# Index keys of the last block beside the preceding one, reordered starts, and a corner product in the triangular inverse

**Profile.** The page is one execution under the profiler, slowest core; times in us unless marked ns, Lnnn a source line. Parts: engine busy times, 40 slices in busy tenths (PEclk is TensorE's granted clock), DMA queues, the critical chain, the costliest instruction groups (busy, mean ns, idle before and its releaser), DMA issues.

```text
span 917.0 us, 16783 instructions
## 1 busy us (share of the span) xinstructions
PE 844.6 (92%) x6500; PEld 512.7 (56%) x6500; DVE 612.2 (67%) x1400; ACT 389.6 (42%) x1226; POOL 247.0 (27%) x254
## 2 busy tenths in 40 slices
PE   4999799999989999999799999986789989989897
PEld 1554434444446666666456666665666566556564
DVE  1344779999999999997566676655565465465432
ACT  3443655776882555554445554531222122022010
POOL 8000000000002465587346521103422222223200
PEclk9999889999999999999789999985899999999999
DMA  5252201030002020001010000043002012011011
GB/s 135 93 198 92 70 7 40 23 116 34 24 30 97 1 91 1 1 1 46 23 48 24 24 25 24 13 150 140 3 1 70 19 53 70 25 48 70 25 47 46
DMA packets 26624, 46.98 MB, mean 51 GB/s; under 512 B 3304, under 2 KB 10768, under 8 KB 26544
## 3 DMA queue, kind: packets, MB, share of 16 engines
q1 hardware_dynamic: 26000, 45.79, 14.7%
q0 software_dynamic: 544, 0.10, 0.3%
HBM read 35.39 MB, written 12.07 MB: 52 GB/s over the span
## 4 chain that ended last, share of the span: by engine, by line
PE 83%; DVE 8%; ACT 5%; issue 3%; DMA 1%; POOL 0%; SPq 0%; DVEq 0%; ACTq 0%
PE ps L1530 18%; PE ps L1758 11%; PE ps L1508 11%; PE ps L1392 6%; PE ps L1581 4%; PE ps L1570 4%; PE ps L1552 4%; PE ps L1664 2%; PE ps L1443 2%; PE ps L1482 2%; PE ps L1687 2%; PE ps L1697 2%; DVE areaQ L1242 1%; PE ps L1656 1%; PE ps L1714 1%
## 5 line engine op out<-in xcount | busy, mean ns | idle before, releaser
L1073 DVE TENSOR_SCALAR_CACHE_REDUCE junk<-scores,iw 128x272 bf16<-128x272 f32 (+6 forms) x224 | 213.6, 954 | 8.2
L1530 PE MATMUL ps<-areaH,areaW 128*128 128x384 f32 (+1 forms) x576 | 168.1, 455 | 1.6 <-ACT areaQ L818 1.6
L1530 PEld LDWEIGHTS ps<-areaH,areaW 128*128 128x128 f32 x576 | 109.4, 190 | 59.9 <-issue 1.8
L1758 PE MATMUL ps<-areaW,areaQ 128*128 128x512 f32 x256 | 120.9, 603 | 8.9 <-DVE areaQ L1358 8.9
L644 POOL TENSOR_TENSOR staging<-staging,areaC 128x520 f32<-128x520 f32 x60 | 87.6, 1496 | 63.2 <-ACT areaC L856 63.2
L1758 PEld LDWEIGHTS ps<-areaW,areaQ 128*128 128x128 f32 x256 | 44.6, 190 | 47.9 <-issue 37.3
L922 ACT COPY scores<-ps 128x128 f32<-128x128 f32 x35 | 9.3, 266 | 140.2 <-PE ps L1684 140.2
L661 POOL TENSOR_TENSOR areaW<-scores,tmp 128x256 f32<-128x256 f32 (+1 forms) x64 | 43.5, 704 | 79.9 <-DVE small L1159 69.1
L1392 PE MATMUL ps<-areaW,areaH 128*128 128x460 f32 (+1 forms) x144 | 59.4, 567 | 6.0 <-DVE areaH L998 5.9
L680 POOL TENSOR_TENSOR areaH<-areaH,masks 128x512 f32<-128x512 f32 x26 | 30.3, 1166 | 106.4 <-PE ps L1684 51.2
L1508 PE MATMUL ps<-areaH,areaW 128*128 128x512 f32 x128 | 56.3, 594 | 0.0
(11 more groups left out here) (255 smaller groups left out, 1419.3 us busy)
## 6 DMA issues: line engine op xcount, KB each, us to landing
areaW<-in_w_in SPq DMA_DIRECT2D x5, 2048.0 KB, 7.9
areaC<-in_x SPq DMA_DIRECT2D x8, 512.0 KB, 3.7
areaW<-in_w_out SPq DMA_DIRECT2D x2, 2048.0 KB, 10.6
areaQ<-in_x SPq DMA_DIRECT2D x8, 512.0 KB, 4.8
y<-areaQ SPq DMA_DIRECT2D x8, 512.0 KB, 2.8
gate_a_scratch<-staging SPq DMA_DIRECT2D x8, 256.0 KB, 2.3
gate_g_scratch<-staging SPq DMA_DIRECT2D x8, 256.0 KB, 2.0
areaW<-gate_a_scratch SPq DMA_DIRECT2D x8, 256.0 KB, 2.8
```

The lines of the kernel that those rows point to most:

```text
L1073: tlink(V.tensor_scalar(junk[:, 0:n], scores[:, SC0[i]:SC0[i] + n], at, init, op, ALU.add, accum_out=cnt[:, i - 1:i]))
L1530: ins = mm(ps[:, n % 4, 0:hi - lo], wslot[:, g % 2, k, 128 * m:128 * m + 128], hT[:, k, lo:hi], start=k == 0, stop=k == KD - 1)
L1758: ins = mm(ps[:, 6 + half_, :], y, wslot[:, half_, k, :], start=k == 0, stop=k == 7)
```

**Old kernel.**

| what | value |
|---|---|
| median of 3 runs | 918.98 us (915.99 to 920.24) |
| profiled execution, own time | 918.74 us |
| its span | 917.0 us |
| PE busy | 844.6 us (92%) |
| DVE / ACT / POOL busy | 612.2 / 389.6 / 247.0 us |
| chain that ended last | PE 83%, DVE 8%, ACT 5%, issue 3% |
| mean granted TensorE clock | 0.963 |

**Task.**

```python
# group A: sparse attention; a token indexer picks 256 keys for each query
idx_logits = einsum('bqhd,bsd->bqhs', qib, ki_p) * IDX_DIM ** -0.5      # 4 index heads of 64
idx_score  = einsum('bqh,bqhs->bqs', wb, relu(idx_logits))
_, sel     = top_k(where(causal, idx_score, -inf), topk)
...
# group B: gated DeltaNet, 4 heads of 128, in chunks
decay = cumsum(g, axis=-1)
amat  = eye + where(strict, einsum('bhncd,bhnsd->bhncs', kb, kc) * gamma, 0)
u     = triangular_solve(amat, vc * beta)                               # lower, unit diagonal
w     = triangular_solve(amat, kb * exp(decay))
```

**Modification.** The last block's keys beyond 1024 (16 of them) are dotted together with the preceding block, into free PSUM columns, and their relu is an instruction of its own; the last block itself then uses the same two PSUM halves as the others. Queries 2 and the gate sums are placed one pair of heads earlier, and VectorE's copy of the sums one head later. The first tile's copy from PSUM stands ahead of the scaling of the second x tile. The `x` product of level 64 makes only the 64x64 corner that `y` reads, its copy covers that corner alone, and `y` contracts over 64 rows.

```diff
         def index_at(p, par):
-            return 1536 * par if KEYS[1 + p // 2] > 1024 else 2048 * (p % 2) + 1024 * par
+            return 2048 * (p % 2) + 1024 * par
+
+        LAST = NB - 1
+        REST, ROOM = KEYS[LAST] - 1024, KEYS[LAST - 1]
...
-                A(R[:, n % N_R, 0:KEYS[i]], pf[:, at:at + KEYS[i]], ACT.Relu).then_inc(s_relu, 1)
+                nk = min(KEYS[i], 1024)
+                A(R[:, n % N_R, 0:nk], pf[:, at:at + nk], ACT.Relu).then_inc(s_relu, 1)
+
+            def relu_rest(m):
+                n, at = HI * (LAST - 1) + 2 * m, index_at(2 * (LAST - 2) + m, 0)
+                src = pf[:, at:at + 2048].rearrange("p (r t) -> p r t", r=2)[:, :, ROOM:ROOM + REST]
+                A(R[:, n % N_R:n % N_R + 2, 1024:1024 + REST], src, ACT.Relu).then_inc(s_rest, 1)
...
                 relu(n)
+                if n == 3:
+                    query(2)
                 if n == 5:
                     act.wait_ge(s_rb, 1)
                     nc.scalar.mul(rowst, ps[0:HA, 3, 0:SKEW], -1.0).then_inc(s_rbe, 1)
-                    query(2)
                 if n == 7:
                     query(3)
+                if n // HI == LAST - 2 and n % 2:
+                    relu_rest(n % HI // 2)
...
+                    elif stage == "x64":
+                        nc.scalar.copy(Xf[s_][64:128, :, 0:64],
+                                       ps[64:128, 2 * s_, 0:256].rearrange("p (h t) -> p h t", h=HG)).then_inc(g_act, 1)
                     else:
                         nc.scalar.copy(Xf[s_], heads(2 * s_)).then_inc(g_act, 1)
...
             for t in range(NT + 3):
+                if t == 1:
+                    dve.wait_ge(s_gain, 48)
+                    h_turned(0)
                 if t < NT:
                     scale_x(t)
-                if t == 1:
-                    dve.wait_ge(s_gain, 48)
-                if 1 <= t <= NT:
+                if 2 <= t <= NT:
                     h_turned(t - 1)
...
                 dve.wait_ge(s_relu, n + 1)
+                if i == LAST:
+                    dve.wait_ge(s_rest, h // 2 + 1)
...
-                if n == 4:
+                if n == 5:
                     dve.wait_ge(s_gp, 1)
...
             def index_dots(p):
                 i, m = 1 + p // 2, p % 2
-                if KEYS[i] > 1024:
-                    pe.wait_ge(s_relu, 2 * p)
-                elif p >= 2:
+                if p >= 2:
                     pe.wait_ge(s_relu, 2 * (p - 1))
+                if i == LAST:
+                    pe.wait_ge(s_rest, m + 1)
...
-                for lo, hi in pieces(KEYS[i]):
+                for lo, hi in pieces(min(KEYS[i], 1024)):
...
+                if i == LAST - 1:
+                    pe.wait_ge(s_ceA, NT)
+                    for par in range(2):
+                        r, at = slice(64 * par, 64 * par + 64), index_at(p, par) + ROOM
+                        ins = mm(pf[:, at:at + REST], qiT[r, m, 128 * LAST:128 * LAST + 128], kiT[r, 1024:1024 + REST],
+                                 start=True, stop=True)
                 ins.then_inc(s_iq, 1)
...
+                if p == 2:
+                    query(2)
                 if p == 3:
+                    gate_sums()
                     pe.wait_ge(s_oneh, 16)
                     pe.wait_ge(s_par, N_PAR)
                     mm(ps[0:HA, 3, 0:SKEW], relt[:, :], oneh[0:N_REL], start=True, stop=True).then_inc(s_rb, 1)
-                    query(2)
                 if p == 4:
-                    gate_sums()
                     query(3)
...
+                        elif l == 64:
+                            ins = mm(ps[64:128, b0, 64 * h:64 * h + 64], ATm[k % 2][s_][:, h, 64:128], Tf[s_][:, h, 0:64],
+                                     start=True, stop=True)
                         else:
                             ins = mm(col(b0, h), ATm[k % 2][s_][:, h, :], Tf[s_][:, h, :], start=True, stop=True)
...
                             if l == 64:
-                                ins = mm(ps[0:64, b1, 64 * h:64 * h + 64], Xf[s_][:, h, 0:64], TTf[r_][:, h, 64:128],
+                                ins = mm(ps[0:64, b1, 64 * h:64 * h + 64], Xf[s_][64:128, h, 0:64], TTf[r_][64:128, h, 64:128],
                                          start=True, stop=True)
```

More of the change, by code:

```diff
@@ L321, in hybrid @@
         s_rb, s_rbe, s_oneh, s_bias = (sem(n) for n in ("bias_rows", "bias_rows_out", "onehot_in", "bias_in"))
+        s_rest = sem("index_relu_rest")
         s_row, s_sk = sem("bias_rows_stored"), sem("skew_written")
```

**Estimate beforehand.** The prediction took TensorE to bound the kernel wherever time can move, with 83% of the chain of waits on it. Its terms 6.7 + 0.6 + 3.3 + 1.5 = 12.1 us gave 906.9 us, range 902 to 912.

**After the run.** The kernel now needs 1.1% less time.

The changed kernel takes 908.30 us (median of 4 runs, 906.98 to 911.53), against 918.91 us (915.99 to 920.24). The ratio is 0.9894, with a 95% interval of 0.9858 to 0.993: 9.7 us by the ratio, 10.6 by the medians. The profiled execution took 908.99 us.

A forecast was written before the change was run, and what follows sets the result against it.

The forecast's parts named there:

- 6.7 + 0.6 us from the index stage: Last index block: second dots run beside first relus, so it ends 6.7 us earlier; clock staying up into projections adds 0.6.
- 1.5 from the start: Kernel start: the second projection can begin near 20 instead of 23.1, part lost to lower clock: 1.5 us.
- In eight tiles that is 3.3 us: Inverse's largest level: eight products take about 0.6 us with 64 columns, against 0.97; 3.3 us over eight tiles.
- The rival by which the kernel would end slower: Eight tiles: shorter products idle TensorE, its clock falls, costing 2 us a tile; about 923 us; chance of slower 0.02.
- the loss that was set aside for a lower clock of an idle TensorE: Kernel start: part of the second projection's move from 23.1 to near 20 lost to lower clock after idling, leaving 1.5 us.
- the gate sums, which only change places, give nothing: Index stage: the gate sums only change places, so they give no gain.

**Why the prediction came out near the time, and which terms were wrong.**

The forecast was 906.9 us (902 to 912), as a sum of 6.7 + 0.6 us from the index stage, 3.3 from the corner product of the triangular inverse and 1.5 from the start; 908.3 was measured. The direction and the place of the main gain were right. The sum was 12.1 us, and by the ratio 9.7 came: with one part of the change at a time, the index stage gave 6.3 us, the corner nothing and the start 3.0. The start's error made up for about half of the corner's, so part of the nearness is luck.

**The main cause is the last index block, and it was foreseen.** With the 16 of its 1040 keys that spill over made beside the preceding block, its dots fit the two alternating halves of PSUM and run beside the relu of the pair before. With that part alone the kernel took 912.2 us against 918.8, ratio 0.9931 (0.99 to 0.9961). In the trace after the change the last block's dots begin at 103.95 us and the up projections, the work behind the index stage, at 109.80; before, at 108.57 and 120.09.

**How much of that is hand-off, and how much is TensorE's clock.** The prediction scaled the new dots at full clock, but counted from a trace with slow dots of 3.39 us, so its 6.7 us held clock that it did not price apart. The time from the first index query to the gates, the work behind the first up projections, shows both parts:

| kernel traced | first query to gates, us |
|---|---|
| before | 43.49 |
| before, second trace | 42.91 |
| corner alone, second trace | 42.06 |
| first tile's copy alone | 40.64 |
| corner alone | 38.94 |
| before, with TensorE kept busy in the waits | 39.06 |
| the split alone | 35.05 |
| all but the corner | 35.10 |
| the whole change | 35.10 |

At full clock the old arrangement needs 38.94 us and the new one 35.05 to 35.10: the overlap is worth 3.9 us. The rest, 0 to 4.55 us, is clock: with the old arrangement TensorE waits 1.97, 2.06 and 2.06 us in a row, and in four of five traces the granted clock was at its lower level (1.2 instead of 2.4 GHz) for part of what followed. With the split two of the three waits are gone and three traces of three ran at full clock. The five old arrangements average 41.6 us, so the split is worth 6.5 us on average, which agrees with the 6.3 us of its ratio. That the waits bring the low clock down on the dots is supported by the kernel before with unread matmuls in them: its trace ran at full clock (39.06 us), and its ten executions had a mean granted clock of 0.969 to 0.971, where six of thirteen without the filling had 0.963 to 0.967. Its median does not support it (915.65 us against 915.56), and the old arrangement can also run at full clock, so it is not proved.

The page TensorE: Matmul & The Clock Gate of the Trainium skill, section A second HAM failure mode: psum-queue depth-cycling, says of another kernel, in bf16, that frequent short idle stretches between its groups of matmuls made the clock go to and fro between its two levels. These traces agree: waits of about 2 us, then a full or a half clock from one execution to the next.

**The step that failed: "In eight tiles that is 3.3 us".** It priced the shorter corner products at 0.4 us in each of eight tiles and set nothing against it in the sum. They did save 0.39 us of TensorE in a steady tile. The output projection behind them lost 0.10 of that (1.81 to 1.91 us until the next instruction), so the period fell by 0.29 us, from 34.09 to 33.80. From the second of the eight corner products to the seventh, the first trace with the corner alone took 168.98 us against 170.44 before, a saving of 1.5 us. Between the first and the second it lost 1.7 us: 26.97 against 25.24, at a granted clock of 0.87 against 1.00. All three traces with the corner show this loss (26.97, 27.77 and 27.80 us, clock 0.82 to 0.87), and none of the six without it (25.23 or 25.24 us, clock 1.00). In two of the three, four projection matmuls in one later tile also took 3.5 to 3.6 us instead of 1.98 after a wait of 1.5 us, in one of them at a mean granted clock of 0.57 over 4 us, which cost 1.6 us once.

So the time shows none of the 3.3 us. With the corner alone the ratio is 1.0005 (0.9974 to 1.0035), which leaves room for a gain of 2.4 us at most; without the corner the rest of the change has 0.9886, with it 0.9894. The mean granted clock of whole executions agrees: 0.963 to 0.968 in four of the whole change, 0.969 to 0.972 in four of the change without its corner, though the two were not run in one series. That a lower clock takes the saving back is thus what the traces show. Why the clock falls with the shorter products is not shown: the wait of 1.5 us stands in all nine traces. Nor need all of the 2.6 us be the corner's, since two of the three traces had run about 1 us faster than before just ahead of the first product, where the kernels do the same work.

**The rival by which the kernel would end slower had the right kind of loss in the wrong size.** It let the clock fall and cost 2 us in each of eight tiles. The traces show 1.7 to 2.6 us once, and 1.6 in one more tile in two of three.

**The start was sized at 1.5 us and gave 3.0 to 3.3.** With the first tile's copy ahead of the second tile's scaling, the second projection moved from 23.13 to 19.84 us, near the 20 that was forecast; with this part alone the ratio is 0.9967 (0.9948 to 0.9986), 3.0 us. The mis-sized term is the loss that was set aside for a lower clock of an idle TensorE: the first projection, the turns of the second x tile and those of the third filled TensorE until then but for 0.25 us, and the second projection took 6.44 us both times.

**That the gate sums, which only change places, give nothing** was right: with the split alone, without that reordering, the up projections begin 31.44 us after the first query, and in the whole change 31.49.

The balance of the trace before and the trace after: 3.3 us at the start, 8.4 in the index stage, 2.0 given back in the DeltaNet stage. Of these 2.0, 1.4 arose between the end of the convolution and the first output tile: 237.5 us before and 239.0 after, where the slow stretch from the first corner product to the second lost 2.6 and the part ahead of it won 1.1. From there on 222.4 us became 222.9: the one slow tile took the saving of the other steady tiles, and the rest lies in the last ones.

**What to carry to other kernels.**

When the last, larger block of a loop no longer fits the double buffer, look for the few columns that spill over and make them beside the block before: 16 keys of 1040 cost 0.15 us a pair of heads, bought 3.9 us of overlap and removed two of three waits. A saving of some tenths of a microsecond per tile on an engine that also waits in each tile should be measured in the whole time: here 0.29 us a tile was taken back by a lower granted clock in two other stretches. And where executions of one kernel differ by 5 us, compare stage by stage at the same clock before a term is sized from one trace.

**What was not expected of the hardware.**

The kernel before, the same program on the same chip, ran at 913.2 to 915.6 us in seven runs and at 918.3 to 921.2 in six, with mean granted clocks of 0.971 to 0.974 and 0.963 to 0.967. On another chip its 19 runs did not part as cleanly (919.49 us at 0.970). The part of such a difference that the traces show is TensorE's granted clock after waits of about 2 us in the index stage: the same set of dots took 2.14, 2.90, 3.39, 3.56, 3.65 or 4.05 us. After a wait of 1.5 us in the DeltaNet tiles the clock stayed up in all but two of the steady tiles that were traced. The stretch between the first two products of the inverse's largest level ran at a granted clock of 1.00 with 128-column products in six traces, and at 0.82 to 0.87 with 64-column products in three. And four projection matmuls behind 64-column products needed 0.10 us more than behind 128-column ones.
